# State-space scan: the direct matrix computed by column tiles and placed by DMA through memory, tables with real and imaginary parts side by side

### What is the reference?

```python
def s5_mixer(h, w_in, lam_re, lam_im, log_step, b_re, b_im, c_re, c_im, d_skip, w_glu, b_glu, w_out):
    u, z = jnp.split(h @ w_in, 2, axis=-1)
    lam = lax.complex(lam_re, lam_im)
    step = jnp.exp(log_step)[:, None]
    lam_bar = jnp.exp(lam * step)
    b_bar = ((lam_bar - 1.0) / lam)[..., None] * lax.complex(b_re, b_im)
    ug = u.reshape(bsz, T, S5_GROUPS, S5_GROUP)
    bu = jnp.einsum('gpi,btgi->btgp', b_bar, ug)
    _, states = lax.associative_scan(_diag_linear_combine, (a_seq, bu), axis=1)   # a_seq = lam_bar at every step
    c = lax.complex(c_re, c_im)
    y = jnp.einsum('gip,btgp->btgi', c, states).real.reshape(bsz, T, S5_WIDTH) + d_skip * u
    y = jax.nn.gelu(y)
    y = y * jax.nn.sigmoid(y @ w_glu + b_glu)
    y = y * jax.nn.silu(z)
    return y @ w_out
```

### Which lines change?

TensorE: each of the four pairs of the direct product goes to PSUM partitions of its own (32j to 32j+31) in the same 128 columns, not to the same 32 partitions in different columns; the product stands ahead of the inputs product. VectorE adds d_skip to the first 32 columns and copies the other 96 into a tile dn5. GpSimd issues a DMA of dn5 to memory and, when it has landed, four DMAs from there to the places in dt5. ScalarE no longer copies into dt5; it lays the rows of b and c for the next chunk side by side as (one, other, minus one) in rows5. With these VectorE makes the real and the imaginary table in one operation of twice the width.

```diff
-        jump5 = sb("jump5", [P, P], within=s)
+        jump5 = sb("jump5", [P, 32], within=s)
+        dn5 = sb("dn5", [P, P], within=s)
...
+        rows5 = con[:, C_TRI:C_MASK].rearrange("p (k j r i) -> p k j r i", k=2, j=4, r=3)
...
+    direct_dram = nc.dram_tensor("direct_scratch", [CHUNKS5, P, P], F32, kind="Internal").ap()
...
         def direct_of(c):
             pe.wait_ge(csel_ready, c + 1)
-            for j in range(4):
-                for x in range(2):
-                    ins = nc.tensor.matmul(bank[4][0:32, j * P:j * P + P], bs5[:, x, j, 0, :],
+            pe.wait_ge(wb_ready, c + 1)
+            for x in range(2):
+                for j in range(4):
+                    ins = nc.tensor.matmul(bank[4][32 * j:32 * j + 32, 0:P], bs5[:, x, j, 0, :],
                                            cs5[:, x, j, 0:4, :].rearrange("p n i -> p (n i)"),
                                            start=x == 0, stop=x == 1)
             ins.then_inc(direct_done, 1)
...
-            pe.wait_ge(direct_ready, c + 1)
+            pe.wait_ge(direct_ready, 16 * 4 * (c + 1))
...
+            direct_of(c)
             inputs_of(c)
-            direct_of(c)
...
-        def direct(c):                                  # ScalarE
-            act.wait_ge(direct_done, c + 1)
-            view = bank[4][0:32, :].rearrange("p (j w) -> p j w", j=4)
-            for q in range(4):
-                at = slice(32 * q, 32 * q + 32)
-                ins = nc.scalar.activation(dt5[at, :, 32 * (3 - q):P], view[:, :, 0:32 * (q + 1)], ACT.Copy)
-            ins.then_inc(direct_copied, 1)
+        def rows_of_chunk(c):
+            four = slice(4 * c, 4 * c + 4)
+            if c:
+                act.wait_ge(csel_ready, c)
+            for kind, (source, one, two) in enumerate(((c5, 1, 0), (b5, 0, 1))):
+                nc.scalar.activation(rows5[:, kind, :, 0, :], source[:, one, four, :], ACT.Copy)
+                nc.scalar.activation(rows5[:, kind, :, 1, :], source[:, two, four, :], ACT.Copy)
+                ins = nc.scalar.activation(rows5[:, kind, :, 2, :], source[:, one, four, :], ACT.Copy, scale=-1.0)
+            ins.then_inc(rows_ready, 1)
...
+        act.wait_ge(s5_loaded, 64)
+        rows_of_chunk(0)
         split_high(act, At(n + 4))
...
         for c in range(CHUNKS5):
...
-            if c:
-                direct(c)
             split_high(act, At(n + 7 + 2 * c))
             if c + 1 < CHUNKS5:
+                rows_of_chunk(c + 1)
                 trig(c + 1)
...
-        def select(target, source, kind, powers, c):    # VectorE: per x two products, two sums; twice
+        def select(target, kind, powers, t1, t2, c):
             four = slice(4 * c, 4 * c + 4)
-            shape = [P, 4, powers, 16]
+            shape = [P, 4, powers, 32]
...
+            lo, hi = (rows5[:, kind, :, r:r + 2, :].rearrange("p j r i -> p j (r i)").unsqueeze(2).to_broadcast(shape)
+                      for r in range(2))
+            size = 4 * powers * 32
+            t1, t2 = (t[:, 0:size].rearrange("p (j n i) -> p j n i", j=4, i=32) for t in (t1, t2))
+            nc.vector.tensor_tensor(t1, lo, re if kind else im, ALU.mult)
+            nc.vector.tensor_tensor(t2, hi, im if kind else re, ALU.mult)
+            dve.drain()
+            for h in range(2):
+                at = slice(64 * h, 64 * h + 64)
+                out = target[at, :, :, 0:powers, 16 * h:16 * h + 16].rearrange("p x j n i -> p (j n) x i")
+                nc.vector.tensor_tensor(out, t1[at].rearrange("p j n (x i) -> p (j n) x i", x=2),
+                                        t2[at].rearrange("p j n (x i) -> p (j n) x i", x=2), ALU.add)
...
-        def skip(c):
-            dve.wait_ge(direct_copied, c + 1)
-            for j in range(4):
-                ins = nc.vector.scalar_tensor_tensor(dt5[:, j, :], jump5[:, :], d5[:, 4 * c + j:4 * c + j + 1], dt5[:, j, :],
-                                                     ALU.mult, ALU.add)
-            ins.then_inc(direct_ready, 1)
+        def direct(c):
+            dve.wait_ge(direct_done, c + 1)
+            if c:
+                dve.wait_ge(direct_stored, 16 * c)
+            nc.vector.scalar_tensor_tensor(dn5[:, 0:32], jump5[:, :], d5[:, c:c + 1], bank[4][:, 0:32], ALU.mult, ALU.add)
+            nc.vector.tensor_copy(dn5[:, 32:P], bank[4][:, 32:P])
+            dve.drain().then_inc(direct_copied, 1)
...
         for c in range(CHUNKS5):
...
+            direct(c)
             scan(c)
-            skip(c)
             split_low(dve, At(n + 7 + 2 * c))
...
+        def place_direct(c):                            # GpSimd
+            pool.wait_ge(direct_copied, c + 1)
+            pool.dma_start(direct_dram[c], dn5[:, :]).then_inc(direct_stored, 16)
+            pool.wait_ge(direct_stored, 16 * (c + 1))
+            for q in range(4):
+                pool.dma_start(dt5[32 * q:32 * q + 32, :, 32 * (3 - q):P],
+                               direct_dram[c].rearrange("(j i) w -> i j w", j=4)[:, :, 0:32 * (q + 1)]).then_inc(direct_ready, 16)
+        for c in range(CHUNKS5):
+            if c >= 2:
                 pool.wait_ge(trig_ready, c - 1)
                 pool.dma_start(turns5[:, c % 2, :], turns_dram[c]).then_inc(turns_loaded[c % 2], 16)
+            place_direct(c)
```

More of the change, by code:

```diff
@@ L44 @@
 MEM_HEADS = 4
+CHUNKS5 = 16
 FOX_SLOT = SSD_GROUPS * 16 + 1
@@ L270, in arrays @@
                           for k in ("s5_c_re", "s5_c_im")], 1).reshape(P, D),
-        "s5_d": np.ascontiguousarray(np.tile(one["s5_d"].reshape(64, 32).T, (4, 1))),
+        "s5_d": cols(one["s5_d"]),
         "s5_bglu": cols(one["s5_b_glu"]),
@@ L487, in program @@
         co5 = sb("co5", [P, 2, 64], within=s)
-        d5 = sb("d5", [P, 64], within=s)
+        d5 = sb("d5", [P, CHUNKS5], within=s)
         spare = small[:, :, :].rearrange("p c n -> p (c n)")
@@ L614, in program @@
     direct_ready = sem("direct_ready")
+    direct_stored = sem("direct_stored")
+    rows_ready = sem("rows_ready")
     turns_stored = sem("turns_stored")
@@ L2349, in program @@
     TURN4, R4 = 0, 1
-    CHUNKS5 = 16
     BLOCK5 = [((i // 4) % 2, i % 4) for i in range(35)] + [(1, 0), (1, 1), (1, 2), (0, 3), (1, 3)]
@@ L2545, in s5_scalar @@
         stack(0, (1, 2), range(16))
-        direct(0)
         for c in range(CHUNKS5):
@@ L2640, in s5_vector @@
         flat = q4.rearrange("p a t -> p (a t)")
-        def select(target, source, kind, powers, c):
+        def select(target, kind, powers, t1, t2, c):
             four = slice(4 * c, 4 * c + 4)
-            shape = [P, 4, powers, 16]
+            shape = [P, 4, powers, 32]
             re, im = (pows5[:, x, 0:powers, kind, four].rearrange("p n j -> p j n").unsqueeze(3).to_broadcast(shape)
                       for x in range(2))
[L2648 to L2666, removed]
@@ L2668, in input_tables @@
         def input_tables(c):
+            dve.wait_ge(rows_ready, c + 1)
             if c:
                 dve.wait_ge(direct_done, c)
-            select(bs5, b5, 1, 4, c)
+            select(bs5, 1, 4, flat, flat[:, 512:1024], c)
             dve.drain().then_inc(bs_ready, 1)
@@ L2678, in output_tables @@
                 dve.wait_ge(y5_done, c)
-            select(cs5, c5, 0, 5, c)
+            select(cs5, 0, 5, flat, w5[:, :, :].rearrange("p a t -> p (a t)"), c)
             dve.drain().then_inc(csel_ready, 1)
@@ L2730, in s5_vector @@
             at = slice(32 * q, 32 * q + 32)
-            nc.vector.tensor_copy(jump5[at, 32 * (3 - q):32 * (3 - q) + 32], ident[at, 32 * q:32 * q + 32])
+            nc.vector.tensor_copy(jump5[at, :], ident[at, 32 * q:32 * q + 32])
         dve.drain()
@@ L2900, in s5_pool @@
         nc.gpsimd.memset(ring5[:, :, :].rearrange("p j k -> p (j k)"), 0.0)
-        nc.gpsimd.memset(jump5[:, :], 0.0)
         pool.drain().then_inc(zeroed, 1)
-        for c in range(2, CHUNKS5):
-            pool.wait_ge(trig_ready, c - 1)
-            pool.dma_start(turns5[:, c % 2, :], turns_dram[c]).then_inc(turns_loaded[c % 2], 16)
+        def place_direct(c):
[7 more added lines that the diff above has]
+            if c >= 2:
+                pool.wait_ge(trig_ready, c - 1)
+                pool.dma_start(turns5[:, c % 2, :], turns_dram[c]).then_inc(turns_loaded[c % 2], 16)
+            place_direct(c)
     POWERS_BEFORE_MIX = SSD_GROUPS + 1 + 2 * 3 + 1 + 2 * 3
```

### Where does the old version spend its time?

How to read it: one execution, slowest core, us unless ns; L and a number is a source line. 1 busy time by engine, 2 the same in 40 slices (tenths; PEclk the granted TensorE clock), 3 DMA queues, 4 the chain that set the end, 5 groups by cost and what they waited for, 6 DMA issues and landing times.

```text
span 3435.7 us, 47775 instructions
## 1 busy us (share of the span) xinstructions
PE 3346.9 (97%) x18278; PEld 2902.5 (84%) x18278; DVE 2388.5 (70%) x3144; ACT 1550.0 (45%) x1911; POOL 237.8 (7%) x273
## 2 busy tenths in 40 slices
PE   8999999999999999999999999999998999999998
PEld 7888888878888877887999998899996888888887
DVE  6877777785555566666899967777667766556566
ACT  4444444444444444443687754444443443443442
POOL 0000000010000013720100000100001100000000
PEclk9999999999999999999999999999999999999999
DMA  6455555545444553443433356645544555555553
GB/s 252 165 183 184 184 184 184 209 164 189 176 179 172 183 190 125 175 156 130 149 117 118 125 191 226 204 157 176 170 164 163 185 185 194 184 188 190 184 189 128
DMA packets 91090, 598.43 MB, mean 174 GB/s; under 512 B 10784, under 2 KB 10864, under 8 KB 30000
## 3 DMA queue, kind: packets, MB, share of 16 engines
q1 hardware_dynamic: 83520, 557.88, 46.0%
q0 software_dynamic: 7408, 38.33, 3.2%
HBM read 590.84 MB, written 5.32 MB: 174 GB/s over the span
## 4 chain that ended last, share of the span: by engine, by line
PE 66%; issue 15%; DVE 13%; DVEq 4%; ACT 2%; POOL 0%; ACTq 0%; DMA 0%; POOLq 0%
PE banks L731 18%; PE banks L733 18%; PE banks L732 18%; DVE WL L698 3%; DVE xc L1424 1%; PE banks L749 1%; PE banks L750 1%; PE banks L751 1%; PE banks L1594 1%; DVEq L2665 1%; DVE stats L828 1%; PE banks L1069 1%; DVEq L2655 1%; DVE xc L1421 1%; PE banks L3320 1%
## 5 line engine op out<-in xcount | busy, mean ns | idle before, releaser
L698 DVE TENSOR_TENSOR WL<-raw,WH 128x2048 fp32r<-128x2048 f32 (+2 forms) x565 | 1190.9, 2114 | 463.9 <-ACT WH L690 449.9
L690 ACT ACTIVATE WH<-raw 128x2048 fp32r<-128x2048 f32 (+2 forms) x575 | 1017.3, 1774 | 774.5 <-PE banks L733 682.0
L731 PE MATMUL banks<-WH,XH 128*128 128x512 f32 (+2 forms) x2784 | 1055.8, 379 | 24.8 <-POOL WL L714 8.8
L733 PE MATMUL banks<-WH,XL 128*128 128x512 f32 (+2 forms) x2784 | 1032.2, 371 | 0.0
L732 PE MATMUL banks<-WL,XH 128*128 128x512 f32 (+2 forms) x2784 | 1030.8, 370 | 0.0
L731 PEld LDWEIGHTS banks<-WH,XH 128*128 128x128 f32 x2784 | 525.6, 189 | 110.8 <-issue 22.1
L733 PEld LDWEIGHTS banks<-WH,XL 128*128 128x128 f32 x2784 | 525.0, 189 | 80.9
L732 PEld LDWEIGHTS banks<-WL,XH 128*128 128x128 f32 x2784 | 526.0, 189 | 77.6 <-issue 1.9
L731 PE MATMUL banks<-WH,YH 128*128 128x512 f32 x976 | 387.0, 397 | 2.3 <-DVE YL L2767 2.0
L733 PE MATMUL banks<-WH,YL 128*128 128x512 f32 x976 | 380.4, 390 | 0.0
L732 PE MATMUL banks<-WL,YH 128*128 128x512 f32 x976 | 380.2, 390 | 0.0
(11 more groups left out here) (454 smaller groups left out, 3572.4 us busy)
## 6 DMA issues: line engine op xcount, KB each, us to landing
raw<-in_stream SPq DMA_DIRECT2D x447, 1024.0 KB, 4.8
raw<-in_stream SPq DMA_DIRECT2D x68, 768.0 KB, 4.2
raw<-in_stream SPq DMA_DIRECT2D x60, 512.0 KB, 3.7
gain<-in_gains POOLq DMA_DIRECT2D x9, 1024.0 KB, 5.1
arow<-acs_scratch POOLq DMA_DIRECT2D x8, 1024.0 KB, 5.1
offs<-in_ln_b POOLq DMA_DIRECT2D x4, 1024.0 KB, 7.2
acc<-in_x SPq DMA_DIRECT2D x2, 1024.0 KB, 7.2
turns_scratch<-trig POOLq DMA_DIRECT2D x16, 128.0 KB, 2.0
```

What stands on the lines that cost most here:

```text
L690: nc.scalar.activation(WH[:, n.first % PARTS, at], raw[:, n.first % RING, at], ACT.Copy).then_inc(hi_ready, 1)
L698: nc.vector.tensor_tensor(WL[:, n.first % RING, at], raw[:, n.first % RING, at], WH[:, n.first % PARTS, at].bitcast(F32), ALU.subtract).th ...
L731: nc.tensor.matmul(out, xh[:, k0 + k, at], wh[:, k, lo:hi], start=start, stop=False)
L733: ins = nc.tensor.matmul(out, xl[:, k0 + k, at], wh[:, k, lo:hi], start=False, stop=stop)
```

### What were the times without the change?

| | before |
|---|---|
| time, median of 3 runs | 3441.24 us (3440.11 to 3444.2) |
| span of the profiled execution | 3435.7 us |
| TensorE matmul busy | 3346.9 us (97%) |
| TensorE weight load busy | 2902.5 us (84%) |
| VectorE busy | 2388.5 us (70%) |
| ScalarE busy | 1550.0 us (45%) |
| GpSimd busy | 237.8 us (7%) |
| window 1680 to 1980 us (most of the chunks), 300 us: TensorE / VectorE / ScalarE busy | 289.79 / 276.72 / 229.12 us |
| the same window: mean granted TensorE clock, DMA share | 0.98, 0.32 |

### Faster or slower?

Change in run time: +0.97%.

| | before | after |
|---|---|---|
| time, median | 3440.68 us (3438.62 to 3444.2) | 3476.01 us (3466.11 to 3476.86) |
| ratio | | 1.0097, 95% interval 1.0085 to 1.0109 |
| span of the profiled execution | 3435.7 us | 3475.2 us |
| VectorE busy, whole span | 2388.5 us | 2359.4 us |
| ScalarE busy, whole span | 1550.0 us | 1536.0 us |

The kernel became 35 us slower, though VectorE and ScalarE have less to do. The range given ended at 3472 us. From the first chunk's direct product to the last one's, fifteen rounds, the stage took 293.2 us before and takes 332.4 now, so the loss of the profiled executions (39.5 us) lies in it. The first nine rounds went from 173.8 to 196.2 us, the last six from 119.4 to 136.3.

What follows compares the result with a forecast made beforehand. VectorE's once-per-chunk chain was taken to set the 19.15 us round: minus 2.3, plus 1.9 and 1.0, gives 19.75, or 9 us over 15 rounds, plus 2 us for placement. Predicted 3452 us, range 3436 to 3472.

Steps and rivals of the forecast that it cites:

- the new order, tiles and tables together: Sixteen-chunk stage: reordered products, column tiles and wider tables together make each round 0.6 us longer, 9 us over 15 rounds.
- the trip: Direct matrix's placement through memory, a store then four loads: mostly hidden except in the first chunk, 2 us.
- the round at 19.75 us: VectorE's round per chunk: 19.15 us, less 2.3 removed, plus 1.9 inputs product and 1.0 direct product.
- 1.0 forecast: TensorE's direct product in four column tiles: neighbours may overlap, about 1.0 us, between 0.6 and 1.94.
- the 1.7 us that the forecast took off VectorE's work: VectorE's round: four skip additions removed, 1.14 us, and input tables made in half the operations, 0.6 us saved.
- 5.2 forecast: Placement through memory: store then loads at 2.6 us per small transfer, 5.2 us if the loads overlap.
- The forecast's dear case: Placement's five transfers all in series, 13 us: would set the round and add another 10 to 20 us in all.
- The opposite case named: Column tiles wholly side by side in 0.5 us, tables slightly cheaper: round about 18.9 us, kernel 3437 us, faster or same.
- The expected gain of tiles and tables: Per chunk: direct product from 1.94 to about 1.0 us; input tables 0.6 us saved, the same estimated for output tables.

### Why was the prediction wrong?

The main cause of the 35 us is a pair of new waits, each about as dear as the other. The direct product and then the inputs product now stand between the output tables and the scan: with the old order put back alone the kernel took 3458.7 us instead of 3476.0. And the direct matrix makes a trip through memory, behind which another load queues: with the trip left out alone (the direct part of the output is then missing) it took 3460.5 us. With both away it took 3434.5, 6 us under before. The forecast had 9 us for the new order, tiles and tables together and 2 for the trip; measured, these are 20.5 us (3460.5 with the trip left out, against 3440.0 before) and 15.6. Both terms were too small, the first because it left out an engine, the second because it left out what else is on the DMA engines and in GpSimd's program. A round below is the time from one chunk's direct product to the next one's, read from one profiled execution of each kernel.

1. *The forecast saw that VectorE would now wait for both products, and put the round at 19.75 us.* The mechanism was right. VectorE's waits for the two products are 15.4 and 29.0 us in the trace, against 1.2 for the inputs product before. For a round bounded by VectorE alone the sum was fair: with the trip left out, later chunks last 19.1 us. The direct product was over-priced (1.0 forecast, 0.65 measured at the high clock; 1.94 before), so the four column tiles do overlap, threefold. The Trainium skill's page "TensorE: Matmul & The Clock Gate", section "Packing small matmuls — row/col tiling", gives 2.38 times for three column tiles of N=512; this trace agrees in kind, with 1.94 / 0.65 = 3.0 for four of 128 columns.

2. *The forecast let VectorE alone set the round: this is the first step that failed.* In the first half of the chunks ScalarE is on the chain as well. Once the state is made it computes sines, lays out inputs and splits weights before VectorE may split its half, and only then come the output tables. The kernel before already stood close to that limit: ScalarE's split ended at 1807.26 us, and VectorE began its half 0.4 us later.

```profile
1805.37 1.89 ACT L690 ACTIVATE WH<-raw 128x2048 fp32r<-128x2048 f32 x1
1807.62 2.29 DVE L698 TENSOR_TENSOR WL<-raw,WH 128x2048 fp32r<-128x2048 f32 x1 [0.17 <-issue]
```

   So of the 1.7 us that the forecast took off VectorE's work ahead of this split (skip 1.14, input tables 0.6) only 0.4 could be passed on. The chain through one chunk of the kernel after:

```profile
1813.83 0.65 PE banks L2399 x16
1814.48 1.94 PE banks L2389 x16
...
1816.44 0.69 DVE w L2690
...
1822.66 0.42 ACT trig L2479
...
1824.29 0.37 ACT uy L2496
...
1827.35 1.82 ACT WH L696
...
1829.19 2.29 DVE WL L704
...
1833.85 0.88 DVEq L2682
```

   That is 20.9 us at the high clock. From the first sine to the end of the split ScalarE takes 6.5 us, as before, and VectorE stands waiting for it (1.58 us in this chunk). With the trip left out the first nine rounds still take 195.4 us, against 173.8 before, and the last six 118.8 against 119.4: what the new order loses on the kernel before, it loses in the first nine.

3. *The forecast held the trip mostly hidden, at 2 us.* It cost 15.6 us (24.2 with the old order). The price was read off a median landing of 2.6 us. A quiet trip bears that out, 6.1 us from the store's issue to the last landing against 5.2 forecast; but behind a 1 MB weight load issued 1.2 to 1.6 us ahead of the store it took 4.0 to 5.6 us until the first load back could be issued, and the two longest trips took 12.6 and 12.7 us. Then TensorE waits for the matrix: 4.2 us in the first chunk (forecast: 2 more than before; measured 4.2 against 2.6) and 2.9 to 3.9 in three others. The Trainium skill's page "DMA: Bandwidth & Descriptors", section "Issuing engines are not separate DMA queues", says that DMAs started by the scalar, sync or gpsimd engine all run on the same 16 DMA engines and interleave; the late stores agree (up to 5.3 us to landing, 1.8 in a quiet trip). The forecast's dear case, five transfers in series at 13 us, 10 to 20 us in all, came near the measured price by chance: the four loads do overlap, and only some trips are late.

4. *What the forecast did not have at all: the load that stands behind the trip in GpSimd's program.* The angles for the next chunk used to be fetched nearly a whole chunk ahead; now their load is issued after the trip, and ScalarE waited for it in seven chunks (51.3 us of waiting, part of it off the chain). Issuing it ahead of the trip, and nothing else, gave 3464.4 us, 11.6 less, only just clear of the noise; with the old order put back too, 3444.3 against 3458.7, 14.4 less, which is clear (ratios to before 1.0011 to 1.003 and 1.0038 to 1.0072). So by these medians more than half of the price of the trip is not the trip but the queue behind it.

5. *Nor did it have the clock.* After TensorE's waits of 3.3 to 5.3 us for the output tables its granted clock is at the lower of two levels: the mean is 0.89 from 1680 to 1980 us, 0.98 before. The direct and the inputs product then last 1.08 and 3.68 us instead of 0.65 and 2.00, and both lie on the chain; rounds with such a pair last 22.7 to 23.0 us, against 20.9. How much of the 35 us is the clock's own is open. Ten idle transposes per chunk in TensorE's wait raised the mean to 0.95, and the kernel came to 3466.3 us. But over the first nine rounds the clock rose from 0.89 to 0.93 and the time stayed at 196.2 us; the gain lay in the last six, where the clock rose from 0.87 to 0.97 and two late trips were no longer late. Which of the two brought it is not shown.

6. *The opposite case named, that the tiles run side by side in 0.5 us and the kernel ends at 3437 us,* had its condition nearly met (0.65 us) and still did not come, since points 2 to 5 were missing from the sum.

The expected gain of tiles and tables exists: without order and trip the round is 17.8 us in the later chunks, 19.1 before. It is held off in the earlier ones by ScalarE's chain (19.6 to 20.0 us), and so only 5.5 us of the whole remain, 3434.5 against 3440.0 for the kernel before in the same set of runs.

### What carries over to other kernels?

When a round of several engines is tight, follow the chain through every engine for one round of each kind, not only through the busiest one: moving a product from beside a table to behind it lengthened the round here, by 1.3 us in the later chunks (17.8 to 19.1) for a product of 2.0, although other work had been shortened. A DMA trip is to be priced next to the largest transfer that may start with it, and one looks at what else the issuing engine has to issue after it: loads for the next chunk belong ahead of a blocking wait. And before a gain is put down to its supposed cause, one looks in which rounds it lies: that of the idle transposes lay in rounds where a DMA was no longer late, and so does not price the clock.

### What did the runs show of the hardware?

- Four column tiles of 32 columns, 128 rows and 128 moving columns in f32 took 0.65 us for sixteen matmul instructions, 1.94 us when all used the same columns.
- A 64 KB store from GpSimd, followed by its wait, let the next DMA be issued after 2.1 us at best, and after 4.0 to 5.6 us when a 1 MB load had been issued 1.2 to 1.6 us ahead of it (five times in the trace of the change).
- A wait of 3.40 us on TensorE was followed by products at 1.08 and 3.68 us, and waits of 1.35, 1.48 and 2.39 us by such at 0.65 and 2.00; but after a wait of 1.53 us the inputs product took 3.12.
